# One unit of columns fewer in the input projection of a hybrid encoder layer: 21 in place of 22

## What was changed

The index key stands once, on rows 0 to 63 of unit 2; the gate's columns and the index weights follow on rows 64 to 83 of the same unit. All later units move down by one, and 21 remain. ACT copies rows 0 to 63 of the unit's result (PSUM) once more, to rows 64 to 127 of a further tile `TWIN`, and the odd index heads read the key there. As 21 is odd, every unit behind the projection changes its slot; slots and load counters are taken from the unit's number. The positions of `between(u, q)` stay as they are, and so does the work in them.

```diff
-IQ, IK, GA, AK, AV, AQ, GR, GQ, GK, GV = 0, 2, 3, 4, 5, 6, 10, 14, 16, 18
-NZ = 22
+IQ, IK, AK, AV, AQ, GR, GQ, GK, GV = 0, 2, 3, 4, 5, 9, 13, 15, 17
+NZ = 21
+TWIN = NZ
+GA = IK
+GA_ROW = 64
...
-        z = place("z", [P, NZ, T])
+        z = place("z", [P, NZ + 1, T])
...
-            paired(Z0 + 2, NZ - 2)
+            paired(Z0 + 2, NZ - 3)
+            low_half(Z0 + NZ - 1, (Z0 + NZ - 1) % 2)
...
             def kept_beside(j):
 
                 act.wait_ge(used, Z0 + 2 + j + 1 + CREDIT)
+                if j == 0:
+                    act.activation(halves(z[HD:P, TWIN, :]), aux[0:HD, 0:2, 0:HALF], ACT.Copy)
                 act.activation(halves(z[:, 2 + j, :]), wide(j), ACT.Copy).then_inc(z_ready, 1)
...
-                    ins = pe.transpose(aux[0:nq, 0, 32 * n:32 * n + 32], z[0:32, GA, t0:t0 + nq], ident[0:32, 0:32])
+                    ins = pe.transpose(aux[0:nq, 0, 32 * n:32 * n + 32], z[GA_ROW:GA_ROW + 32, GA, t0:t0 + nq],
+                                       ident[GA_ROW:GA_ROW + 32, GA_ROW:GA_ROW + 32])
...
-                keys = ikT_sample[rows, :] if m // IDX_HEADS == 3 else z[rows, IK, 0:nk]
+                keys = ikT_sample[rows, :] if m // IDX_HEADS == 3 else z[rows, TWIN if h % 2 else IK, 0:nk]
...
-                    ins = pe.matmul(aux[:, 2 * j + half, 0:HALF], w_a2[:, P * j:P * j + P],
-                                    z[0:LOWRANK, GA, HALF * half:HALF * (half + 1)], start=True, stop=True)
+                    ins = pe.matmul(aux[:, 2 * j + half, 0:HALF], w_a2[GA_ROW:GA_ROW + LOWRANK, P * j:P * j + P],
+                                    z[GA_ROW:GA_ROW + LOWRANK, GA, HALF * half:HALF * (half + 1)], start=True, stop=True)
...
-            mark(vec.tensor_copy(ikT_sample[:, PAST:LSAMPLE], z[:, IK, NPROMPT:T]))
+            vec.tensor_copy(ikT_sample[0:HD, PAST:LSAMPLE], z[0:HD, IK, NPROMPT:T])
+            mark(vec.tensor_copy(ikT_sample[HD:P, PAST:LSAMPLE], z[HD:P, TWIN, NPROMPT:T]))
...
-    padding = np.zeros((D, P - LOWRANK - IDX_HEADS), np.float32)
-    out["w_in"] = units(np.concatenate([iq, ik, ik, ga, iw, padding, ak, av, paired, gr, gq, gk, gv], axis=1))
+    padding = np.zeros((D, P - HD - LOWRANK - IDX_HEADS), np.float32)
+    out["w_in"] = units(np.concatenate([iq, ik, ga, iw, padding, ak, av, paired, gr, gq, gk, gv], axis=1))
```

More of the change, by code:

```diff
@@ L129, in program @@
         iw = place("iw", [P, 4, 32])
-        w_a2 = place("w_a2", [LOWRANK, 2 * P])
+        w_a2 = place("w_a2", [P, 2 * P])
         small = place("small", [P, 12])
@@ L165, in program @@
         mixed_lo = [place(f"mixed_lo{k}", [P, T], F32R, offset=where) for k, where in enumerate(
-            [g_at + 4 * n * T for n in (AQ, AQ + 1, AQ + 2, AQ + 3, IQ, IQ + 1, GA)] + [score_at])]
+            [g_at + 4 * n * T for n in (AQ, AQ + 1, AQ + 2, AQ + 3, IQ, IQ + 1, TWIN)] + [score_at])]
         y = place("y", [P, KD, T], F32, offset=h_at)
@@ L333, in load_ffn @@
                 with sp.Fori(1 if n == 1 else 0, NF) as f:
-                    load(f * 2 + first, 0, w_gate[f])
-                    load(f * 2 + (first + 1), 1, w_up[f])
+                    load(f * 2 + first, first % 2, w_gate[f])
+                    load(f * 2 + (first + 1), (first + 1) % 2, w_up[f])
                     if n == 1:
@@ L340, in load_down @@
                     for q, (k0, nk) in enumerate(DOWN_PARTS):
-                        load(i * 8 + (down_first + 4 * j + q), q % 2, w_down[i * 2 + j][:, k0 * P:(k0 + nk) * P], nk)
+                        load(i * 8 + (down_first + 4 * j + q), (down_first + q) % 2, w_down[i * 2 + j][:, k0 * P:(k0 + nk) * P], nk)
                 with sp.Fori(0, KD // 2 - 1) as i:
@@ L375, in _ @@
             sp.wait_ge(used, Z0 + CREDIT)
-            for dst, name in ((const[:, :], "const"), (small[:, 0:6], "small"), (w_a2[:, :], "w_a2"),
+            for dst, name in ((const[:, :], "const"), (small[:, 0:6], "small"), (w_a2[GA_ROW:GA_ROW + LOWRANK, :], "w_a2"),
                               (kT_sample[:, 0:PAST], "cache_kT"), (ikT_sample[:, 0:PAST], "cache_ikT"),
@@ L382, in _ @@
                     load(i * 2 + (Z0 + j), j, I["w_in"][i * 2 + j])
+            load(Z0 + NZ - 1, (Z0 + NZ - 1) % 2, I["w_in"][NZ - 1])
             for j in range(2):
-                load(WOUT + j, j, I["w_out"][j])
+                load(WOUT + j, (WOUT + j) % 2, I["w_out"][j])
             sp.wait_ge(v_ready, 2)
@@ L397, in _ @@
                 for j in range(2):
-                    load(i * 2 + (WOUT + j), j, I["w_out"][i * 2 + j])
+                    load(i * 2 + (WOUT + j), (WOUT + j) % 2, I["w_out"][i * 2 + j])
             load_ffn(2, FFN2, DOWN2)
@@ L426, in ahead @@
                     for s in range(4):
-                        low_half(i * 4 + (first + 2 + s), s % 2)
+                        low_half(i * 4 + (first + 2 + s), (first + s) % 2)
                 for s in range(4):
-                    low_half(down_first - 2 + s, s % 2, KD if s < 2 else DOWN_PARTS[s % 2][1])
+                    low_half(down_first - 2 + s, (down_first + s) % 2, KD if s < 2 else DOWN_PARTS[s % 2][1])
                 with pool.Fori(0, KD // 2 - 1) as i:
                     for q in range(8):
-                        low_half(i * 8 + (down_first + 2 + q), q % 2, DOWN_PARTS[q % 2][1])
+                        low_half(i * 8 + (down_first + 2 + q), (down_first + q) % 2, DOWN_PARTS[q % 2][1])
                 for q in range(6):
-                    low_half(down_first + 4 * KD - 6 + q, q % 2, DOWN_PARTS[q % 2][1])
+                    low_half(down_first + 4 * KD - 6 + q, (down_first + q) % 2, DOWN_PARTS[q % 2][1])
                 for s in range(2 if next_size else 0):
-                    low_half(down_first + 4 * KD + s, s, next_size)
+                    low_half(down_first + 4 * KD + s, (down_first + s) % 2, next_size)
             def paired(first, count):
@@ L440, in paired @@
                     for s in range(2):
-                        low_half(i * 2 + (first + s), s)
+                        low_half(i * 2 + (first + s), (first + s) % 2)
             for s in range(2):
@@ L499, in round_unit, with round_next @@
                 act.activation(w_hi[:, slot, 0:nk, :], raw[:, slot, 0:nk, :], ACT.Copy).then_inc(rounded, 1)
-            def round_next(u, slot, nk=KD):
-                round_unit(16 * (u // 2 + 1), u, slot, nk)
+            def round_next(u, nk=KD):
+                round_unit(16 * (u // 2 + 1), u, u % 2, nk)
             def rms(n):
@@ L536, in norm @@
                 if n:
-                    round_next(first + 2, 0)
+                    round_next(first + 2)
                 for k in range(KD):
@@ L543, in norm @@
                         if k < 2:
-                            round_next(k, k)
+                            round_next(k)
                         act.wait_ge(shift_ready, k // 2 + 1)
                     if n and k == 2:
-                        round_next(first + 3, 1)
+                        round_next(first + 3)
                     act.wait_ge(scaled, KD * n + k + 1)
@@ L581, in ffn @@
                     silu_late()
-                    round_next(first + 4, 0)
+                    round_next(first + 4)
                     silu_beside()
-                    round_next(first + 5, 1)
+                    round_next(first + 5)
                 with act.Fori(0 if n == 1 else 1, NF // 2 - 1) as i:
                     for s in range(4):
-                        round_unit(i * 32 + (8 * first + 16 * (s // 2) + 32), i * 4 + (first + 2 + s), s % 2)
+                        round_unit(i * 32 + 16 * ((first + s) // 2 + 2), i * 4 + (first + 2 + s), (first + s) % 2)
                         if s % 2 == 0:
@@ L590, in ffn @@
                 for s in range(4):
-                    round_next(down_first - 2 + s, s % 2, KD if s < 2 else DOWN_PARTS[s % 2][1])
+                    round_next(down_first - 2 + s, KD if s < 2 else DOWN_PARTS[s % 2][1])
                     if s % 2 == 0:
@@ L595, in ffn @@
                     for u in range(4 * KD - 2):
-                        round_next(down_first + 2 + u, u % 2, DOWN_PARTS[u % 2][1])
+                        round_next(down_first + 2 + u, DOWN_PARTS[u % 2][1])
                         if u % 4 == 3:
@@ L601, in ffn @@
                         for q in range(8):
-                            round_unit(i * 64 + (8 * down_first + 16 * (q // 2) + 32), i * 8 + (down_first + 2 + q), q % 2,
+                            round_unit(i * 64 + 16 * ((down_first + q) // 2 + 2), i * 8 + (down_first + 2 + q), (down_first + q) % 2,
                                        DOWN_PARTS[q % 2][1])
                     for q in range(6):
-                        round_next(down_first + 4 * KD - 6 + q, q % 2, DOWN_PARTS[q % 2][1])
+                        round_next(down_first + 4 * KD - 6 + q, DOWN_PARTS[q % 2][1])
                 for s in range(2 if next_size else 0):
-                    round_next(down_first + 4 * KD + s, s, next_size)
```

(23 more changed lines are left out.)

## What the kernel has to compute

```
x = x + 0.5 * gt1 * swiglu(mod(rmsnorm(x)))
z = mod(rmsnorm(x)) @ w_in      # columns: gq 256, gk 256, gv 512, ga 16, gr 512,
                                # aq 512, ak 128, av 128, iq 256, ik 64, iw 4
# group A: gated linear attention over gq, gk, gv; decay from (ga @ w_a2 + b_a)
# group B: index scores = sum_h iw_h * relu(iq_h . ik), h = 0..3 of width 64;
#          the best k keys of each query, softmax attention over them
x = x + gt2 * (concat(A, B) @ w_out)
x = rmsnorm(x + 0.5 * gt3 * swiglu(mod(rmsnorm(x))))
```

## Baseline

| | |
|---|---|
| time, median of 3 | 1273.03 us (1271.94 to 1273.15) |
| span of the profiled execution | 1271.9 us |
| fastest of the three runs, beside the span | 1271.94 us |
| PE busy | 1217.6 us, 96% |
| DVE busy | 730.8 us, 57% |
| POOL busy | 435.3 us, 34% |
| ACT busy | 370.0 us, 29% |
| chain that ended last: PE | 86% of the span |
| matmuls of the loop over units 4 to 21 (three groups) | 66.0 + 62.0 + 62.0 us |

### One profiled run, no edit

How to read it: one execution, slowest core, us unless ns; L and a number is a source line. 1 busy time by engine, 2 the same in 40 slices (tenths; PEclk the granted TensorE clock), 3 DMA queues, 4 the chain that set the end, 5 groups by cost and what they waited for, 6 DMA issues and landing times.

```text
span 1271.9 us, 22853 instructions
## 1 busy us (share of the span) xinstructions
PE 1217.6 (96%) x9027; PEld 1157.9 (91%) x9027; DVE 730.8 (57%) x1113; ACT 370.0 (29%) x578; POOL 435.3 (34%) x204
## 2 busy tenths in 40 slices
PE   4999999999999998999998999989999999999995
PEld 1899999999999998888777778989999999999995
DVE  4878888888666436684894647884232323222213
ACT  4422222222222234552443443352222222211112
POOL 1234444444343333232223202423333333333342
PEclk9899999999999998999999988999999999999998
DMA  9445454544344432122110011212222222222322
GB/s 373 153 165 169 161 167 162 167 163 161 121 139 145 122 134 82 51 66 67 51 57 2 1 43 34 83 51 95 79 80 81 82 81 82 74 79 80 88 80 85
DMA packets 39299, 132.13 MB, mean 104 GB/s; under 512 B 4864, under 2 KB 6032, under 8 KB 37840
## 3 DMA queue, kind: packets, MB, share of 16 engines
q1 hardware_dynamic: 39248, 131.43, 31.2%
HBM read 128.05 MB, written 3.36 MB: 103 GB/s over the span
## 4 chain that ended last, share of the span: by engine, by line
PE 86%; issue 8%; POOL 2%; DVE 1%; DMA 1%; ACT 1%; POOLq 0%; SPq 0%; ACTq 0%
PE acc L885 65%; PE acc L1193 9%; PE aux L907 2%; POOL w_lo L420 1%; PE acc L926 1%; PE acc L1244 1%; DVE h_lo L1423 1%; DMA ada_units<-w_ada_units_in 1%; PE acc L1276 1%; PE aux L1100 1%; PE aux L1112 1%; PE aux L1128 1%; PE aux L1048 1%; PE aux L1083 0%; PE aux L1072 0%
## 5 line engine op out<-in xcount | busy, mean ns | idle before, releaser
L420 POOL TENSOR_TENSOR w_lo<-raw,w_hi 128x1024 fp32r<-128x1024 f32 (+2 forms) x182 | 410.1, 2254 | 768.9 <-ACT w_hi L499 768.9
L499 ACT ACTIVATE w_hi<-raw 128x1024 fp32r<-128x1024 f32 (+2 forms) x182 | 175.9, 967 | 729.1 <-PE acc L885 645.5
L885 PE MATMUL acc<-h_hi,w_hi 128*128 128x288 f32 x1312 | 282.0, 296 | 3.3 <-POOL w_lo L420 3.3
L885 PE MATMUL acc<-h_hi,w_lo 128*128 128x288 f32 x1312 | 281.8, 296 | 0.0
L885 PE MATMUL acc<-h_lo,w_hi 128*128 128x288 f32 x1312 | 281.4, 296 | 0.0
L885 PEld LDWEIGHTS acc<-h_hi,w_hi 128*128 128x128 f32 x1312 | 211.7, 189 | 3.7 <-POOL w_lo L420 2.1
L885 PEld LDWEIGHTS acc<-h_lo,w_hi 128*128 128x128 f32 x1312 | 212.0, 190 | 0.0
L885 PEld LDWEIGHTS acc<-h_hi,w_lo 128*128 128x128 f32 x1312 | 211.3, 189 | 0.0
L1464 DVE CUSTOM_DVE_ANT_0 aux<-ada,cond_all 128x1024 f32<-128x1024 f32 x112 | 187.4, 1673 | 21.1 <-issue 12.6
L885 PE MATMUL acc<-g_hi,w_hi 128*128 128x288 f32 x704 | 151.3, 296 | 0.0
L885 PE MATMUL acc<-g_hi,w_lo 128*128 128x288 f32 x704 | 151.3, 296 | 0.0
(11 more groups left out here) (234 smaller groups left out, 1370.7 us busy)
## 6 DMA issues: line engine op xcount, KB each, us to landing
ada<-w_ada_rows_in SPq DMA_DIRECT2D x56, 512.0 KB, 3.4
raw<-w_gate_in SPq DMA_DIRECT2D x44, 512.0 KB, 3.6
raw<-w_up_in SPq DMA_DIRECT2D x44, 512.0 KB, 3.3
raw<-w_down_in SPq DMA_DIRECT2D x32, 384.0 KB, 3.1
raw<-w_in_in SPq DMA_DIRECT2D x22, 512.0 KB, 3.3
raw<-w_down_in SPq DMA_DIRECT2D x32, 320.0 KB, 2.9
ada_units<-w_ada_units_in SPq DMA_DIRECT2D x8, 1024.0 KB, 17.3
raw<-w_out_in SPq DMA_DIRECT2D x8, 512.0 KB, 3.7
```

What stands on the lines that cost most here:

```text
L420: pool.tensor_tensor(w_lo[:, slot, 0:nk, :], raw[:, slot, 0:nk, :], w_hi[:, slot, 0:nk, :].bitcast(F32), ALU.subtract).then_inc(split, 1)
L499: act.activation(w_hi[:, slot, 0:nk, :], raw[:, slot, 0:nk, :], ACT.Copy).then_inc(rounded, 1)
L885: ins = pe.matmul(acc[:, 2 * b + half, 0:HALF], w[:, slot, n, :], a(k)[:, HALF * half:HALF * (half + 1)], start=first and n == 0 and m == ...
```

## Timing with the edit

About level: a run takes 0.26% less time than it did.

The changed kernel took 1268.16 us (median of 20 runs, 1264.09 to 1274.01), the kernel before 1271.70 us (median of 20). The ratio is 0.9974, 95% interval 0.9962 to 0.9986: 3.3 us faster (0.0026 x 1271.7), between 1.8 and 4.8.

What follows compares the result with a forecast made beforehand. PE was taken to set the time over the projection, with DVE binding k_block once the last unit is gone. 5.7 us less 0.1 gave 5.6 off 1273.0, so 1267.4 us, range 1264.6 to 1270.4.

Steps and rivals of the forecast that it cites:

- the sum: Whole kernel: 5.7 us gained at the recurrence less 0.1 for added work, so 5.6 off 1273.0 us.
- 5.7 of the unit's 6.5 us: Projection loop's end: the last unit's 6.5 us of pure PE falls away; k_block and recurrence start 5.7 us earlier.
- DVE's selection binds next: Before k_block: POOL's part, 8.4 us earlier, no longer binds; DVE's score step ends at 666.5, k_block starts about 667.6.
- the second copy costs 0 to 0.3 us: ACT at 500.3 us: added copy of about 0.6 us just fits before the next rounding; counted 0 to 0.3 us.
- the slots, the second DVE copy and one more table load: Small DVE copy and table load for earlier Silu units lie in idle time; changed slots alter no order.
- the recurrence moves up by as much as k_block: Recurrence, which waits on k_block: starts 5.7 us earlier, as k_block does.
- the unlikely case of a further 12 us: Longer thin stretch without the dense last unit: 12 us more at half clock, ending at 1275 us; slower given 0.04.
- The price of half clock: In the case against the gain: a further 12 us at half clock costs about 6 to 8 us.
- that term: DVE's last step before k_block: score step at 665.91 us, 0.56 us long, ending at 666.5.

Runs made afterwards that it cites:

- the second and third profile: Changed kernel, no edit, timed again twice against the kernel before: 1269.37 us, ratio 0.9982, then 1267.77 us, ratio 0.9976.

## Afterwards

### Why the prediction was right in direction and too high in size

It said 1267.4 us (1264.6 to 1270.4), 5.6 us faster; the kernel took 1268.16 us and is 3.3 us faster (1.8 to 4.8). The time lies in the range, the gain below what was forecast. That the time came within 0.8 us is in part luck: the sum started from 1273.03 us, the median of three runs, and over 20 runs the kernel before has 1271.70. From there 5.6 us off would be 1266.1, 2.1 us too low.

**What makes the kernel faster** is PE's time for the removed unit; nothing else of the change is worth as much as the runs can tell. With the 48 matmuls of a unit put back behind the last one and all the rest of the change kept, the kernel was as slow as before (ratio 1.0009, 0.9991 to 1.0027), and the start of k_block (what POOL makes for the first additions of the recurrence) moved back to 171.9 us behind the start of the projection's loop.

**That 5.7 of the unit's 6.5 us would arrive at the recurrence, because DVE's selection binds next**: right. k_block starts 166.2 to 166.3 us behind the loop's start in all three profiles of the changed kernel and at 171.9 in the kernel before, 5.7 us less. With the last four steps of the selection left out it started at 162.9, right behind POOL's memset: DVE was what held it.

**That the second copy costs 0 to 0.3 us, and the slots, the second DVE copy and one more table load nothing**: right. With the unit's matmuls put back those parts stood alone (with a load and a rounding less), and the trace was within 0.1 us of the kernel before over 284.6 us.

**That the recurrence moves up by as much as k_block, and all behind it too**: this step failed. The sum took the 5.7 us at k_block for 5.7 us at the end, with no cost of clock in it; half clock was named, but as the unlikely case of a further 12 us that turns the sign. It comes in part every time. PE's wait used to stand behind a dense unit and lasted 1.83 us; now PE waits 2.3 to 2.9 us for DVE, behind unit 20, which is broken up by attention work. In three of three profiles of the changed kernel the granted clock then fell to 0.50 for 6.8 us (1.00 in the kernel before and with the matmuls put back). From the start of k_block to the second group of the recurrence's additions these profiles took 8.53, 8.84 and 8.79 us, against 6.22 before, so 2.3 to 2.6 us of the gain were given back there. With 16 or 24 matmuls whose results nobody reads put into the wait, the clock stayed at 1.00 in both profiles and the stretch took 6.21 us. With the last four steps of the selection left out the long wait was gone (0.9 us is PE's longest there), no dense unit stood ahead, and the clock stayed at 1.00 too, with 6.22 us. That PE's long wait for DVE causes the drop, and the drop that loss, is thereby shown. Removing the unit changed two things at once, a longer wait and thinner work ahead of it; whether this long wait would have been harmless behind a dense unit was not run.

The price of half clock was also wrong: 6 to 8 us for a further 12 us, or 0.5 to 0.7 for each, where 6.8 us of it cost 2.3 to 2.6, or 0.34 to 0.38 for each.

The tail behind it is a second place: from the last additions to the output projection it lasted 23.3 us before and 27.5, 26.0 and 23.4 us in the three profiles. In the longest PE was at half clock without a break from about 745 to 776 us. And 1.4 us came back in the second and third profile, in which a stretch of half clock near the end of the additions was missing that the kernel before has (10.47 us for that piece in place of 11.88).

The timed runs give the size of both together. The mean clock of a run was 0.9764 +- 0.0004 in the kernel before (58 runs) and 0.9748 +- 0.0004 in the changed one (44 runs), and within a kernel 0.01 of mean clock goes with 7.7 us. So 0.0015 x 770 = 1.2 us of the gain went with the clock; at equal clock the changed kernel is 4.4 us faster, and the means differ by 3.2 us (1271.59 and 1268.38). The slope is a correlation between runs, so this division is an estimate.

**What stays open**: filling the wait removed the local drop but not the loss in the mean (1268.38 us in both), though its two profiles took 278.6 and 279.2 us from the start of the projection's loop to the third unit of the output projection, and those without took 279.3 to 285.1. The traces show one place where that can go: both filled profiles have the stretch of half clock near the end of the additions, with its 1.4 us, which two of three unfilled ones lack. Two or three profiles are too few to stand for the mean, as they range from the fastest run of twelve to the slowest of twenty, and the 0.8 us of uncertainty can hide the rest. So the drop costs 2.3 to 2.6 us where it stands, but how much of the 2.3 us between 5.6 and 3.3 it makes in the mean, beside what comes and goes later, is not settled.

### What to carry to other kernels

Removing a dense block of matmuls moves the wait behind it up against the thin work ahead, and may lengthen it: count what that wait will do to the clock, and take part of the gain off (here 2.3 to 2.6 us at the place itself, 2.3 us of 5.6 in the measured time). A cure at one place need not show in the whole: 16 matmuls in the wait whose results nobody reads brought the local 2.3 to 2.6 us back, and no time in the mean. Find the engine that binds once the first one is gone, and read its last step from the trace of before: that term came out to 0.1 us. Hold stages of several profiles against each other from a common start, since one profile can be the slowest of twenty.

### What the runs showed of the hardware

- Whole stages repeat to 0.1 us from profile to profile (71.79 to 71.80 us for the additions in five kernels at like clock), while the whole time of one kernel spreads over 10 us (1264.09 to 1274.01). The spread goes with the mean clock of the run, 7.7 us for 0.01. As 0.01 of the mean is 25 us at half clock (0.01 x 1270 / 0.5), a microsecond at half clock cost some 0.3 us by this estimate and not 0.5. Single stretches gave 0.34 to 0.38 us (2.3 to 2.6 us for 6.8). Where the rest hides was not looked into.
- PE's busy share in the records does not tell at which clock it runs: from 745 to 750 us in the changed kernel it was busy 4.94 of 5 us, with the small matmuls of the recurrence and the attention, at a clock of 0.50. The records themselves are longer at half clock (2.34 us in place of 1.37 for the same eight matmuls).
- The drop behind unit 20 lasted 6.8 us in each of the three profiles of the changed kernel, far longer than the 2.3 to 2.9 us for which PE waited for DVE as it began.
